# Last gates of a hybrid conv/pool encoder layer: norm additions put between VectorE's products, "x times g" moved into its wait for the root, one pair of squares two sigmoids later

**Profiler page.** The page is one execution under the profiler, slowest core; times in us unless marked ns, Lnnn a source line. Parts: engine busy times, 40 slices in busy tenths (PEclk is TensorE's granted clock), DMA queues, the critical chain, the costliest instruction groups (busy, mean ns, idle before and its releaser), DMA issues.

```text
span 741.1 us, 13393 instructions; the slowest of 8 cores (736.6 to 741.1 us)
## 1 busy us (share of the span) xinstructions
PE 701.6 (95%) x4424; PEld 438.0 (59%) x4424; DVE 492.9 (67%) x876; ACT 262.9 (35%) x476; POOL 201.4 (27%) x244
## 2 busy tenths in 40 slices
PE   4799999999999999999899999999999999999883
PEld 2355555555666666666566666666656666666441
DVE  3676686878844559647763798657754869455764
ACT  3536626431335641000543652000544540004673
POOL 4537442742006410001033200001022000012675
PEclk9999999999999999999999999999999999999997
DMA  8996200015619864879933499679963785846015
GB/s 170 212 180 194 65 1 1 2 28 95 111 27 159 142 105 83 148 128 156 173 71 58 70 191 190 123 127 155 168 121 57 135 171 111 141 73 96 1 52 178
DMA packets 23507, 82.77 MB, mean 112 GB/s; under 512 B 2224, under 2 KB 14000, under 8 KB 17040
## 3 DMA queue, kind: packets, MB, share of 16 engines
q0 software_dynamic: 12128, 66.34, 53.3%
q1 hardware_dynamic: 10592, 14.68, 6.7%
q10 hardware_dynamic: 720, 0.88, 0.4%
HBM read 137.95 MB, written 8.59 MB: 198 GB/s over the span
## 4 chain that ended last, share of the span: by engine, by line
PE 83%; DMA 6%; DVE 4%; ACT 3%; issue 3%; POOL 1%; POOLq 0%; DVEq 0%; ACTq 0%; SPq 0%
PE ps L390 26%; PE ps L430 26%; PE ps L346 14%; PE ps L371 8%; PE ps L448 5%; DMA arena<-w_in 3%; DMA arena<-w_down 2%; PE ps L380 2%; DVE arena L763 1%; PE ps L438 1%; DVE arena L568 1%; ACT arena L1175 1%; DVE arena L698 1%; DMA arena<-xt 1%; PE ps L357 0%
## 5 line engine op out<-in xcount | busy, mean ns | idle before, releaser
L390 PE MATMUL ps<-arena 128*128 128x344 bf16 (+1 forms) x1536 | 232.1, 310 | 0.0
L430 PE MATMUL ps<-arena 128*128 128x344 bf16 (+1 forms) x1344 | 198.5, 310 | 1.4 <-DMA arena<-w_down 1.2
L390 PEld LDWEIGHTS ps<-arena 128*128 128x128 bf16 x1536 | 150.1, 98 | 77.6 <-issue 2.1
L1235 ACT ACTIVATE arena<-arena 128x344 bf16<-128x344 f32 (+1 forms) x192 | 91.4, 489 | 266.3 <-DVE arena L698 265.7
L430 PEld LDWEIGHTS ps<-arena 128*128 128x128 bf16 x1344 | 131.3, 98 | 68.1 <-issue 2.4
L698 DVE TENSOR_SCALAR arena<-ps 128x344 f32<-128x344 f32 (+1 forms) x192 | 97.3, 516 | 65.3 <-ACT arena L1235 39.7
L346 PE MATMUL ps<-arena 128*128 128x416 bf16 (+1 forms) x640 | 123.7, 344 | 6.7 <-DMA arena<-w_in 6.7
L346 PEld LDWEIGHTS ps<-arena 128*128 128x128 bf16 x640 | 62.9, 99 | 60.9 <-issue 12.4
L756 DVE TENSOR_TENSOR arena<-arena,ps 128x344 f32<-128x344 f32 (+1 forms) x84 | 43.1, 514 | 62.5 <-PE ps L430 62.3
L1175 ACT ACTIVATE arena<-arena 128x1376 f32<-128x1376 f32 (+2 forms) x42 | 57.4, 1395 | 74.8 <-DVE arena L756 64.7
L448 PE MATMUL ps<-arena 128*128 128x344 bf16 (+1 forms) x384 | 68.3, 314 | 6.2 <-DVE arena L763 5.8
(11 more groups left out here) (81 smaller groups left out, 512.6 us busy)
## 6 DMA issues: line engine op xcount, KB each, us to landing
arena<-w_up POOLq DMA_DIRECT2D x24, 1024.0 KB, 10.1
arena<-w_down POOLq DMA_DIRECT2D x24, 1024.0 KB, 9.8
arena<-w_gate POOLq DMA_DIRECT2D x12, 512.0 KB, 12.7
arena<-xt SPq DMA_DIRECT2D x6, 832.0 KB, 8.8
arena<-w_in POOLq DMA_DIRECT2D x8, 512.0 KB, 21.0
yt<-arena SPq DMA_DIRECT2D x10, 344.0 KB, 2.7
yt<-arena SPq DMA_DIRECT2D x8, 352.0 KB, 13.3
arena<-w_out POOLq DMA_DIRECT2D x2, 1024.0 KB, 39.6
```

The source lines that it names most:

```text
L390: mm = h.matmul(ps[:, 0:MS[m]], lhsT=w[:, k, c % 4 * 128:c % 4 * 128 + 128], rhs=hm(m)[:, k, :], start=(k == 0), stop=(k == 7))
L430: mm = h.matmul(ps[:, 0:n], lhsT=w[:, k, :], rhs=f[:, k, :], start=(first and k == 0), stop=(k == 15), skip_group_check=not first)
L1235: h.activation(out=FB_(p, c % 2, half)[:, c // 2, :], in_=TMP[u % 6][:, 0:n], func=AF.Square).then_inc(f_done, 1)
```

**Starting point.**

| | us |
|---|---|
| median of 3 runs (lowest, highest) | 742.3 (741.84, 809.19) |
| the profiled execution's own time | 742.71 |
| its span on the slowest core (core 3) | 741.1 |
| spans of the eight cores | 736.6 to 741.1 |
| granted TensorE clock of the cores, mean | 0.989 to 0.993 |
| busy: TensorE | 701.6 (95%) |
| busy: VectorE | 492.9 (67%) |
| busy: ScalarE | 262.9 (35%) |
| busy: GpSimd | 201.4 (27%) |

**Task.**

```python
def _layer(x, ...):
    h = _rms(x, g_mix); z = h @ w_in
    # gated conv on 512 channels, multi-scale pooling on 512 channels -> a, b
    x = x + concatenate([a, b]) @ w_out
    f = relu(_rms(x, g_mlp) @ w_up)
    x = x + (f * f) @ w_down
    x = x + (p @ w_ple) * sigmoid(_rms(x, g_ple) @ w_ple_gate)   # the change acts here
    return x
y = _rms(x, g_final)
```

**Patch.** On VectorE three of the five additions of tile 5's gate norm, which stood together between the products of tile 3 and those of tile 4, now stand one by one ahead of the first three products of tile 4. The eight `gh` of tile 5, which stood behind products 5, 6 and 7 of tile 4, now stand behind products 4 (four of them), 5 (two) and 6 (two). On ScalarE the second half of tile 3's squares for its final norm stands behind sigmoid 3 of tile 4 in place of sigmoid 1. GpSimd waits for the column sum of tile 5's gate norm before the last addition of tile 3's final norm, so that the two norms' counts stay in order.

```diff
@@ vector
             if d == 6:
                 adder(v, h, 5, 2, 0, 0)
                 adder(v, h, 5, 2, 0, 1)
-        adder(v, h, 5, 2, 1, 0)
-        adder(v, h, 5, 2, 1, 1)
-        adder(v, h, 5, 2, 0, 2)
         for d in range(KD):
+            if d < 3:
+                adder(v, h, 5, 2, *((1, 0), (1, 1), (0, 2))[d])
             g_prod(4, d)
-            if d >= 5:
-                for k in {5: (0, 1), 6: (2, 3, 4), 7: (5, 6, 7)}[d]:
-                    gh(5, k)
+            for k in {4: (0, 1, 2, 3), 5: (4, 5), 6: (6, 7)}.get(d, ()):
+                gh(5, k)
         for d in range(KD):
             y(3, d)
             g_prod(5, d)
@@ scalar
                     squares(5, 2, d - 4)
                 if (m, d) in ((3, 3), (4, 4)):
                     root(m + 1, 2)
-                if m == 4 and d == 1:
+                if m == 4 and d == 3:
                     squares(3, 3, 1)
                 if (m, d) == (3, 7) or (m, d) == (4, 6):
                     squares(m, 3, 0)
@@ gpsimd
                 g_add(m, 0)
                 norm_adds(m - 1, 3, (1, 0))
                 g_add(m, 1)
-                norm_adds(m - 1, 3, (1, 1), (0, 2))
+                norm_adds(m - 1, 3, (1, 1))
+                p.wait_ge(n_mm, NI[5, 2] + 1)
+                norm_adds(m - 1, 3, (0, 2))
                 g_add(m, 2)
                 g_add(m, 3)
             if m == 4:
```

**After the run.** The edit saved 0.57% of the run time.

The changed kernel took 738.74 us against 742.51 us (medians of six runs each). The ratio is 0.9943, 95% interval 0.9928 to 0.9959, which is 4.2 us less (3.0 to 5.3). In two of the changed kernel's six runs and in one of the other's, half of the chip ran at a lower clock and the time was 809 to 866 us; the ratios of this text leave such runs out, and the medians of the rest are 738.0 and 742.3 us. The change makes the kernel faster by more than the measurement is uncertain, and by far less than 2%.

A forecast was written before the change was run, and what follows sets the result against it. The prediction took TensorE to bound the last gates except for two waits for VectorE. Its terms, 0 + 2.1 + 0.6 = 2.7 us less, gave 739.7 us, range 738.1 to 741.7.

The forecast's parts named there:

- The last matmul of tile 5's chunk 0 comes 2.1 us sooner: TensorE's second wait, tile 5's gate: "x times g" start at 704.4, last matmul at about 709.4, not 711.48; gain 2.1 us.
- The first wait hardly changes; I count 0: TensorE's 2.11 us idle ahead of the column sum of tile 5's gate norm: stays about the same, gain 0.
- The low clock may go, one chance in two, 1.2 us: Tile 5's chunk 1, 2.50 us where 1.33 is usual: may save 1.2 us, one chance in two, so 0.6.
- GpSimd's additions for tile 4's final norm cap the gain at about 3.3 us: Tile 4's final norm: its GpSimd additions wait for other things, which caps the gain at about 3.3 us.
- The delay by the products and the squares could make it slower: Tile 5's gate norm: column sum and root about 1 us later, low clock on more matmuls, time 743.5 us.

**Why the prediction was right in its range and its main term, and which steps missed.**

The main cause of the gain is that tile 5's eight "x times g" start as soon as the root is there. VectorE had idled 3.67 us for a sigmoid behind ScalarE's table switch, the last 1.9 us of them with the root's result already in PSUM; now the "x times g" fill that time, and TensorE gets the gate of tile 5 sooner and with fewer gaps. Moved alone, they took 2.4 us off the kernel (ratio 0.9968, 0.9955 to 0.9982) of the 4.2 us of the whole change (0.9943, 0.9928 to 0.9959); with them put back, the rest of the change gave 0.9 us (ratio 0.9988, 0.9975 to 1.0001). The mean span of all cores in these runs says the same: 738.7 us before, 736.7 with the "x times g" moved alone, 738.1 with all but them, 735.7 with the whole change except one pair of squares, whose move gave nothing.

The gain has three parts. From the start of tile 4's squares to the start of VectorE's last five products a core without a low clock took 52.95 us before. With the "x times g" moved alone it took 51.83, so 1.12 us are theirs. The whole change takes 51.30: 0.53 us more, from the additions placed between the products, as the squares gave nothing and GpSimd's new wait shows no idle of its own (its last addition of tile 3's final norm starts 0.20 us behind the one before it in both kernels). And five of the eight cores took 54.44 to 54.67 us before, because TensorE's clock had fallen to half for 3.4 us: this cost 1.5 to 1.7 us, gone on all eight cores after the change. On the slowest core this makes 54.64 - 51.29 = 3.35 us, nearly the whole difference of the profiled spans (741.1 and 737.7). So the lost low clock is as large a part there as the new order itself.

- **"The last matmul of tile 5's chunk 0 comes 2.1 us sooner": right.** It came 2.8 us sooner on the slowest core, of which 0.6 us are the earlier root, leaving 2.2 us for this step. Its value at the end was smaller than the forecast took it to be: on a core without a low clock, with the "x times g" moved alone, that matmul came 2.2 us sooner and the end 1.12 us sooner. The rest was given back behind GpSimd's additions (below).
- **"The first wait hardly changes; I count 0": missed.** The column sum of tile 5's gate norm came 0.53 us sooner. Before, it waited for product 0 of tile 4, which ended at 698.75 us; now it waits for the last addition, which stands behind products 0 and 1. The forecast had this addition end at 698.8. Its own terms (693.85 + 3.32 + 0.97 for the additions, 0.88 for two products) give 699.0, so that the sum would have come 0.3 us later and not at the same time; it names no reason for the difference. The addition ended at 698.21, as the additions got shorter: the two small ones took 0.80 us each in their new places, where they had taken 1.04 and 0.97. They were still stretched: the same addition takes 0.52 us when GpSimd is idle, as the same engine's row of 16 us earlier in the kernel before shows, with GpSimd idle until 682.14,

```profile
681.04 0.52 DVE L584 TENSOR_TENSOR arena<-arena 128x344 f32<-128x344 f32 x1 [0.17 <-DVE arena L568]
```

  and the product took 0.50 to 0.52 us beside a busy GpSimd as well as without it. The products read one input from PSUM, the additions both from SBUF. That agrees with the Trainium skill, "GPSIMD Engine Reference", section "Specifications", which says that GpSimd's SBUF interfaces are shared with VectorE and that instructions with two SBUF inputs contend. No run took GpSimd's work away from these additions, so contention is the reading that fits and not one that was tested. The product between two additions also fills the 0.17 us that the last addition had waited for the one before it. How the gain splits between the two was not measured apart.
- **"The low clock may go, one chance in two, 1.2 us": right that it can go, too small and in part for the wrong reason.** It cost 1.5 to 1.7 us and sat on five of eight cores in the profiled execution, the slowest among them. The forecast had the shorter run of pieces in tile 5's chunk 0 save it, but it has two places: behind those pieces, and behind the 2.1 us of idle ahead of the column sum. With the "x times g" moved alone, chunk 0's place was clean on all cores and five showed it at the other. It left all eight only when both stretches were thicker: in the whole change, and in the two kernels in which repeated matmuls filled what was thin. The kernel before with both stretches filled ran 2.4 us faster than the kernel before (ratio 0.9968, 0.9956 to 0.998) while doing more work. This is why the two halves of the change add up to less alone (2.4 and 0.9 us) than together (4.2): each half leaves one thin stretch behind. The intervals would allow plain addition; the clocks by core decide it.
- **"GpSimd's additions for tile 4's final norm cap the gain at about 3.3 us": right in the profile (3.35 us).** At the end of tile 5's chunk 1 the slowest core is 4.2 us ahead (714.69 - 676.51 against 710.41 - 676.40). At the column sum of tile 4's final norm it is 3.5 us ahead, and 3.35 at the end. TensorE waits 0.51 us there for GpSimd's last addition, and the chain that ended last now runs through GpSimd, VectorE and ScalarE. By line, from 704 to 719 us of the changed kernel:

```profile
by line: DVE arena L763 25.4%; POOL arena L568 23.2%; issue 20.3%; POOL arena L1504 18.1%; ACT arena L1173 9.1%; DVE arena L769 5.5%; POOLq L96 0.9%; POOL arena L584 0.6%; ACTq L96 0.1%
```

  The same window of the kernel before:

```profile
by line: PE ps L448 41.0%; DVE arena L763 21.3%; issue 15.7%; PE ps L438 11.2%; DVE arena L769 5.6%; ACT arena L1241 5.4%; ACT L1241 0.2%; DVEq L96 0.1%; ACTq L96 0.1%
```

  The gates' matmuls (L438 and L448) made up half of the chain there; none is left in it. By this chain, more speed on TensorE alone would buy nothing in this stretch.
- **"The delay by the products and the squares could make it slower": it did not.** The column sum did not come later, and with the squares put back to their old place the kernel took 738.64 us against 738.74.

The total, 4.2 us against the 2.7 forecast, differs by the 0.53 us counted as 0 and by some 1 us more for the clock (1.5 to 1.7 in place of 0.6), less what is given back behind GpSimd; in the profile they come to 3.35 us. That the time still lay in the range owes something to luck, as two missed terms were both too small and the cap took part of them back.

What stays open: in every run the timed difference was 0.3 to 1.3 us larger than that of the longest closing stretches (4.2 and 3.35 us for the whole change, 2.4 and 1.66 for the kernel with both stretches filled, 2.4 and 1.15 for the "x times g" moved alone). Two things on record go that way. The profiled execution of the changed kernel was, at 739.25 us, the slowest of the four that its ratio counts (the others took 737.76 to 738.22). And the kernel before may meet the low clock more often than in its profile: the mean granted clock of all its cores is 0.9914 there and 0.9899 over 25 other executions, while with the change (the squares put back) it is 0.9932 and 0.9930. Where in the kernel the clock was low in those is not on record.

**What to carry to other kernels.**

Where an in-order engine idles for a result behind a table switch of another engine, look for work in its list whose inputs came before the switch: here the root's own output was ready, and moving its eight readers ahead of the product that waited gave the largest part of the gain. Read the clock of TensorE core by core, not from the slowest core alone, before a low stretch is priced or its cause is named, and look for it in more than one execution; when one cause is mended, look whether another thin stretch takes the low clock over. And where two engines are close behind the first, compute where they cap the gain before counting it.

**What the runs showed of the hardware.**

Behind one gap of 2.1 us in TensorE's work the granted clock fell to its lower level, 1.2 GHz, for the matmuls that followed (0.55 of full speed over the next three microseconds on one core; eight gate matmuls in 2.1 to 2.5 us where 1.33 is usual), though the work behind the gap was dense. It did so on five of eight cores in two kernels and on none in a third that does the same up to there. With a gap of 1.58 us, 24 cores of three kernels showed none behind it, nor did 16 cores of two kernels in which repeated matmuls filled most of the gap. On the slowest core of the kernel before, the clock was at half for 3.4 us, and 1.5 to 1.7 us were lost by it. The Trainium skill, "TensorE: Matmul & The Clock Gate", section "What's actually happening", names these two levels and says that the clock follows how busy the engine has been of late, and that the moment of the change varies from run to run; the traces agree. Repeating matmuls into a bank that was going to hold the same numbers kept the clock up and left the result as it was.
